# Eight squares with their own sums on ScalarE in the norm of K and Q

### What does this kernel compute?

```python
def rms_norm(x, gain):
    xf = x.astype(jnp.float32)
    y = xf * lax.rsqrt(jnp.mean(xf * xf, axis=-1, keepdims=True) + RMS_EPS)
    return (y * gain.astype(jnp.float32)).astype(x.dtype)

h = modulate(rms_norm(x, norm_mix[i]), shift1, scale1)
q, k, v = jnp.split(h @ w_qkv, 3, axis=-1)
q = rms_norm(q.reshape(B, S, DA_HEADS, 2, DA_HEAD_DIM), q_gain) * (DA_HEAD_DIM ** -0.5)   # DA_HEAD_DIM = 64
k = rms_norm(k.reshape(B, S, DA_HEADS, 2, DA_HEAD_DIM), k_gain)
v = v.reshape(B, S, DA_HEADS, 2 * DA_HEAD_DIM)
# ... differential attention, output projection, gated residual, squared-ReLU MLP
```

### Which lines change?

The one square of 512 columns becomes eight squares of 64 columns, each with `accum_out` into its column of `ms`. VectorE's `sums` goes, and with it its semaphore; what waited for the sum (the square root, and TensorE's fourth product after it) waits for the last square. The wait that keeps `ms` from being overwritten moves from VectorE to ScalarE. `sum_late` keeps its four blocks, in two pieces where there were three.

```diff
--- before.py
+++ after.py
@@ -347,7 +347,6 @@
         pend_ok = sem("pend_ok")
         whole_ok = sem("whole_ok")
         sq_ok = sem("sq_ok")
-        ss_ok = sem("ss_ok")
         sd_ok = sem("sd_ok")
         rs_ok = sem("rs_ok")
         kn_ok = sem("kn_ok")
@@ -607,11 +606,17 @@
 
                 def squares(u):
                     act.wait_ge(whole_ok, u.n + 1)
-                    nc.scalar.activation(ps[u.n % 4][:], kn[:], ACT.Square).then_inc(sq_ok, 1)
+                    if u.of_kind >= 2:
+                        act.wait_ge(kn_ok, u.of_kind - 1)
+                    for m in range(MAPS):
+                        at = slice(m * HD, (m + 1) * HD)
+                        a = nc.scalar.activation(ps[u.n % 4][:, at], kn[:, at], ACT.Square,
+                                                 accum_out=ms[:, u.of_kind % 2, m:m + 1])
+                    a.then_inc(sq_ok, 1)
 
                 def deviations(u):
                     at = u.of_kind % 2
-                    act.wait_ge(ss_ok, u.of_kind + 1)
+                    act.wait_ge(sq_ok, u.of_kind + 1)
                     nc.scalar.activation(ms[:, at], ms[:, at], ACT.Sqrt, bias=keep.eps[:], scale=1.0 / HD
                                          ).then_inc(sd_ok, 1)
 
@@ -811,13 +816,6 @@
                                                    scalar=root[:, at:at + 1], in1=shift_b[:], op0=ALU.mult, op1=ALU.add
                                                    ).then_inc(whole_ok, 1)
 
-                def sums(u):
-                    dve.wait_ge(sq_ok, u.of_kind + 1)
-                    if u.of_kind >= 2:
-                        dve.wait_ge(kn_ok, u.of_kind - 1)
-                    nc.vector.tensor_reduce(ms[:, u.of_kind % 2], ps[u.n % 4][:].rearrange("p (g d) -> p g d", d=HD),
-                                            mybir.AxisListType.X, ALU.add).then_inc(ss_ok, 1)
-
                 def root_of_sums(u):
                     dve.wait_ge(sd_ok, u.of_kind + 1)
                     nc.vector.reciprocal(ms[:, u.of_kind % 2], ms[:, u.of_kind % 2]).then_inc(rs_ok, 1)
@@ -912,9 +910,7 @@
                     if u.kind == "v":
                         sum_late(u, slice(0, DB))
                     else:
-                        sum_late(u, slice(0, 2))
-                        sums(u)
-                        sum_late(u, slice(2, 3))
+                        sum_late(u, slice(0, 3))
                         root_of_sums(u)
                         scaled(u)
                         sum_late(u, slice(3, HB))
@@ -1017,7 +1013,7 @@
                     elif before.kind == "v":
                         pe.wait_ge(whole_ok, before.n + 1)
                     else:
-                        pe.wait_ge(ss_ok, before.of_kind + 1)
+                        pe.wait_ge(sq_ok, before.of_kind + 1)
                     for d in range(DB):
                         if u.chunk == 0 and u.tile % GN == 0:
                             pe.wait_ge(hlo_ok, DB * (u.tile // GN) + d + 1)
```

### What does the profiler show before the change?

One profiled execution on the slowest core, in us unless ns is written; L12 is line 12 of the kernel. 1 busy time (PEld: TensorE's weight loads), 2 busy tenths in 40 slices (PEclk: granted clock), 3 DMA queues, 4 the chain that ended last, 5 costly groups with the idle time before them and its releaser, 6 DMA issues. The chain is left out here.

```text
span 860.8 us, 10478 instructions; the slowest of 8 cores (846.9 to 860.8 us)
## 1 busy us (share of the span) xinstructions
PE 798.9 (93%) x3972; PEld 645.5 (75%) x3972; DVE 531.4 (62%) x923; ACT 318.6 (37%) x501; POOL 52.9 (6%) x73
## 2 busy tenths in 40 slices
PE   4899796999999999988999978999999799999998
PEld 1778585788887888877888734656677799999997
DVE  3799675655687566877111176887858655555554
ACT  3644140322224222434100034765865544444441
POOL 0000200200002000030000000000212000000000
PEclk9878677789999999988999999999999999999999
DMA  8960815534427343171234198798645476656521
GB/s 260 305 217 30 258 60 147 184 121 135 144 88 224 108 134 98 38 219 35 64 79 167 44 278 288 226 294 293 236 164 182 132 213 196 193 187 190 184 79 50
DMA packets 89224, 140.80 MB, mean 164 GB/s; under 512 B 5588, under 2 KB 57893, under 8 KB 87077
## 3 DMA queue, kind: packets, MB, share of 16 engines
q1 hardware_dynamic: 80288, 108.03, 39.4%
q0 software_dynamic: 8640, 31.46, 11.4%
q10 hardware_dynamic: 246, 0.64, 0.2%
HBM read 121.03 MB, written 19.08 MB: 163 GB/s over the span
## 5 line engine op out<-in xcount | busy, mean ns | idle before, releaser
L1009 PE MATMUL ps_p<-w_hi,h_hi 128*128 128x512 f32 x544 | 229.3, 422 | 7.7 <-DVE w_lo L770 6.5
L1009 PE MATMUL ps_p<-w_lo,h_hi 128*128 128x512 f32 x544 | 223.3, 411 | 0.0
L1009 PE MATMUL ps_p<-w_hi,h_lo 128*128 128x512 f32 x544 | 223.3, 410 | 0.0
L1009 PEld LDWEIGHTS ps_p<-w_hi,h_hi 128*128 128x128 f32 x544 | 113.9, 209 | 29.3 <-issue 4.5
L1009 PEld LDWEIGHTS ps_p<-w_hi,h_lo 128*128 128x128 f32 x544 | 113.5, 209 | 22.3
L1009 PEld LDWEIGHTS ps_p<-w_lo,h_hi 128*128 128x128 f32 x544 | 113.9, 209 | 20.8 <-issue 0.5
L610 ACT ACTIVATE ps_p<-kn 128x512 f32<-128x512 f32 x36 | 21.7, 604 | 164.2 <-DVE kn L810 164.2
L1317 ACT ACTIVATE sc<-sc,low 128x2048 f32<-128x2048 f32 (+1 forms) x32 | 50.6, 1586 | 81.6 <-DVE low L1405 81.6
L1903 DVE TENSOR_TENSOR w_lo<-w_raw,w_hi 128x2048 fp32r<-128x2048 f32 x15 | 34.4, 2294 | 71.2 <-ACT w_hi L1871 71.2
L1941 PE MATMUL ps_h<-h_hi,w_hi 128*128 128x256 f32 x256 | 71.8, 280 | 1.8 <-PEq L1594 1.8
L1941 PE MATMUL ps_h<-h_lo,w_hi 128*128 128x256 f32 x256 | 71.7, 280 | 0.0
(11 more groups left out here) (197 smaller groups left out, 1198.2 us busy)
## 6 DMA issues: line engine op xcount, KB each, us to landing
w_raw<-in_mlp_w SPq DMA_DIRECT2D x32, 1024.0 KB, 6.7
ada_late<-in_w_ada POOLq DMA_DIRECT2D x16, 1024.0 KB, 6.5
bias<-bias_row SPq DMA_DIRECT2D x8, 2048.0 KB, 11.9
ada_early<-in_w_ada SPq DMA_DIRECT2D x8, 1024.0 KB, 13.4
k_t<-done SPq DMA_DIRECT2D x32, 256.0 KB, 2.3
k_keys<-k_t SPq DMA_DIRECT2D x32, 256.0 KB, 6.1
v_keys<-v SPq DMA_DIRECT2D x32, 256.0 KB, 7.0
v<-done SPq DMA_DIRECT2D x25, 256.0 KB, 2.4
```

What stands on the lines that cost most here:

```text
L1009: mm = nc.tensor.matmul(ps[u.n % 4][:], h[:, half, d, tokens], w[:, d], start=(d == 0 and k == 0), stop=(d == DB - 1 and k == 2))
```

### How long did it take before?

| | before |
|---|---|
| median time, us (3 runs) | 864.88 (863.28 to 927.13) |
| profiled execution: its own time, us | 862.53 |
| span of the slowest core (core 7), us | 860.8 |
| busy, TensorE / VectorE / ScalarE, us | 798.9 / 531.4 / 318.6 |
| 245 to 285 us: TensorE / VectorE / ScalarE busy of 40 us | 39.70 / 31.47 / 14.80 |
| 285 to 325 us: the same | 40.00 / 25.02 / 9.53 |
| 365 to 405 us: the same, granted clock | 32.40 / 29.87 / 15.43, 0.84 |
| 370 to 410 us: granted clock | 0.83 |
| the square, L610: count, mean ns | 36, 604 |
| the sum, L818: count, median ns | 36, 684 |

### What did the forecast say?

TensorE was taken to set the pace in K and Q units, with normalising beside it. Ordinary units 4 us, chunk changes 8 us and clock 3 us summed to +15 us: 880 us, range 869 to 902.

### What happened to the run time?

The kernel now needs 1.5% more time.

| | before | with the change |
|---|---|---|
| median of the comparison on one chip, us | 864.08 | 877.32 |
| ratio (95% interval) | | 1.0147 (1.0089 to 1.0205) |
| profiled execution: its own time / span of the slowest core, us | 862.53 / 860.8 | 874.70 / 872.6 |
| first to last scaling of `kn`, median of 8 cores, us | 233.5 | 244.5 |
| what TensorE stood waiting in it, 0.9 us of each behind its own matmuls, median of 8 cores, us | 8.4 | 17.3 |

The kernel became 1.5% slower (0.9 to 2.1%), about 12.7 us. Of these 11.0 us lie between the first and the last scaling of `kn`, the stage in which the change acts; the other 1.7 us are less than the interval of the ratio can tell from nothing.

What follows compares the result with a forecast made beforehand.

Steps and rivals of the forecast that it cites:

- ordinary K units: K units away from chunk changes: 0.3 us stall in every short unit, none in long ones, 14 x 0.3 = 4 us.
- the clock: Where chunks change: the granted clock, 0.83 there already, may stay low for one more stretch, 3 us.
- the changes of chunk: Units where chunks change: no slack, TensorE waits for kn and w_lo; four units at 2.1 us give 8 us.
- The cost of a map: ScalarE's 64-column square with accumulator read: read reached in about 0.25 us, 0.35 us a map, 2.8 us for eight.
- the root 1.9 us later: Normalising chain of a unit: the sqrt starts about 3.4 us after the first square, 1.9 us later than before.
- the copy of the earlier unit: ScalarE, behind the eight squares: about 0.6 us, formerly hidden behind VectorE's sum, now ahead of the sqrt.
- The wait for `w_lo`: At chunk changes: TensorE waits 3.7 us at once for w_lo, which VectorE makes behind the scaling; within the 8 us.
- The way to 905 us: Slower than 2% (0.40): 0.45 us a map, K units stall about 1 us, some 30 us, chunk changes 12 us more.

### Why was the prediction right in its sum and wrong in its terms?

The forecast was 880 us (869 to 902), most likely within 2% of before. Measured were 877.32 us, +1.5% (0.9 to 2.1%). The mechanism was right: the chain that normalises a K or Q unit runs beside TensorE's next product, the change makes it longer, and VectorE's freed time buys nothing. The sum of 15 us had three terms: 4 us for ordinary K units, which cost nothing; 3 us for the clock, which cost next to nothing; and 8 us for the changes of chunk, whose size came out by two errors. The stage measured +11.0 us.

**The cause.** The time from the first square to the square root grew from 1.4-1.5 to 2.49 us, and TensorE waits for the scaled `kn` and what stands behind it in VectorE's order. Its waits in the stage (from the first to the last scaling of `kn`, median of the cores) grew from 8.4 to 17.3 us and the stage from 233.5 to 244.5 us. That latency alone does it was shown by making the chain as long in the old kernel, with repeated squares of the old kind: 2.42 us, and a stage of 244.1 us. All kernels but the last one below fall in one order:

| kernel | square to root, us | stage, us | ratio |
|---|---|---|---|
| one square, one sum over all maps | 1.20 | 232.8 | 0.9968 |
| before | 1.38-1.52 | 233.5 | 1 |
| eight squares, sum on VectorE | 2.01 | 238.2 | 1.0072 |
| the change, copy of the earlier unit behind the root | 2.06 | 240.0 | 1.0074 |
| before, squares repeated | 2.42 | 244.1 | 1.0117 |
| the change | 2.49 | 244.5 | 1.0147 |
| the change, shift row made in VectorE's gap | as the change | 240.8 (238.6 to 239.7 on the four cores whose clock didn't fall early in the stage) | 1.0062 |

From 1.5 us on, a microsecond of chain costs about 11 us of stage (11.0 us for the 1.0 us that the change adds), though all 36 units have it: it is felt in about a third of them. The time from one `whole` (VectorE brings a unit to `kn`) to the next shows where, as the median of the cores (on cores 6 and 7 the first row was 70.9 and 70.3 us before, as their granted clock was 0.81 at its start):

| intervals between the 36 units | before, us | with the change, us |
|---|---|---|
| the first 11, ordinary K units | 67.3 | 67.3 |
| 5 around the end of the first K chunk | 31.9 | 36.5 |
| the next 11, ordinary K units | 67.3 | 67.3 |
| 8 around the end of the second K chunk and the Q chunk | 66.9 | 73.0 |

On core 3, 12 of these 13 intervals grew, by 0.5 to 1.1 us each. One shrank, by 1.0 us: there VectorE waits for a transfer (`ada_late`), 3.5 us before and 1.5 us with the change, and that took up the longer chain.

**The cost of a map (one 64-column square with its read): predicted 0.35 us, measured 0.24.** The prediction took the time to the read from a 1024-column activation of the attention and subtracted the streaming of the other columns, which left 0.25 us. A 64-column square reaches its read in 0.15 us. The prediction put the root 1.9 us later; it was 1.0 to 1.1. That the copy of the earlier unit would come onto the chain was right: 0.56 us from its start to the root's, and putting it behind the root made the chain 0.43 us shorter and took the ratio from 1.0147 to 1.0074.

The Trainium skill, "ScalarE: Activation LUTs", section "What ACT_TABLE_LOAD costs", states 186 ns + 0.833 ns a column for an ACTIVATE with immediate scale and bias, and 93 ns of overlap between neighbours: an estimate of 239 ns for 64 columns and 146 ns from start to start. The run with eight squares and no sums shows 209 ns and about 0.15 us, so the pace agrees and the single duration is shorter, and the measured one counts; the accumulator read adds 0.09 us to it here.

**The stall in ordinary K units: predicted 14 x 0.3 = 4 us, measured none.** The prediction set 1.9 us of longer chain against 1.62 us of slack in every second unit. The chain grew by 1.0 us there, and 0.65 us of slack is left, from the end of the scaling to the transposes; in the units between it is 1.1 us. The 22 intervals of the table that took as long as before show the same.

**The changes of chunk: predicted 4 units x 2.1 = 8 us, measured 8.4 us more waiting for `kn`, in eight places where there was one (core 3).** The size came out near by luck, from two errors. The growth per unit was half of what was said. And the prediction looked only at the units right at the change of chunk, with the split of the weights (the making of the low parts `w_lo`) behind them; it missed the two units near the end of each K chunk, the twelfth and thirteenth of sixteen, behind whose scaling VectorE makes the shift row. There VectorE went from 6.96 to 8.07 us a unit, against TensorE's 6.1. Before, the slack just covered that (0.12 us was left); with the change it didn't, and TensorE waited 0.7 us and then 1.9 us. With the shift row made one block at a time in eight units, where VectorE waits for the square root, these four waits of 4.8 us went away, the five intervals around the end of the first K chunk fell from 36.5 to 33.2 us, and the ratio fell to 1.0062 with the chain as long as ever.

**The clock: predicted 3 us, one more stretch; measured 1.4 us of slower matmuls on core 3, which cost next to nothing.** After the wait of 1.93 us the granted clock fell. Core 3, busy time of TensorE, its weight loads, VectorE, ScalarE and GpSimd by stretch (the last three numbers are the granted clock, the DMA share and GB/s), before and then with the change:

```profile
251.00:255.00 4.00, 4.00 (x23) 3.29 (x22) 3.46 (x9) 2.04 (x5) 0.88 (x1) 1.00 0.48 116
```

```profile
251.00:255.00 4.00, 3.98 (x16) 3.31 (x17) 2.34 (x5) 2.40 (x17) 0.88 (x1) 0.62 0.57 172
...
355.00:359.00 4.00, 4.00 (x20) 3.37 (x21) 0.75 (x1) 2.55 (x18) 0.00 (x0) 1.00 0.12 37
```

A clock of 0.62 is a mix of 2.4 and 1.2 GHz: seven matmuls started 0.43 us apart there, where they start 0.23 us apart at 2.4 GHz, which makes 7 x 0.20 = 1.4 us. After the wait of 1.47 us at the end of the second K chunk, shown by the last row, it did not fall. Nor did it on core 7 after the same wait as on core 3 (TensorE's rows, then the stretch behind the first of them):

```profile
254.12 0.66 PE L1041 MATMUL ps_q<-ident,kn 128*128 128x128 f32 x4 [1.95 <-DVE kn L826]
...
269.16 0.65 PE L1041 MATMUL ps_q<-ident,kn 128*128 128x128 f32 x4 [1.16 <-DVE kn L826]
```

```profile
254.00:258.00 4.00, 3.88 (x21) 3.39 (x22) 2.44 (x6) 2.30 (x17) 0.88 (x1) 1.00 0.49 123
```

And the stage wasn't shorter there: the five intervals around the end of this chunk are 36.5 us on core 3 and 36.3 us on core 7, the whole stage 244.5 and 244.9 us. VectorE with its split of the weights sets the pace behind this place, so a TensorE at full clock only waits for it, 1.16 us at 269.16 us. So the extra stretch was there, on seven of the eight cores, but only about 0.2 us of it reached the time.

**The wait for `w_lo`** grew by 1.0 us (3.8 to 4.8), as VectorE makes it behind the scaling; this was forecast within the 8 us. In all, on core 3 the waits grew by 8.6 us (8.4 for `kn`, 1.0 for `w_lo`, less 0.8 for the modulation sum `acc`). They aren't the whole 11.0 us of the stage, since slower matmuls and waits stand in for each other, as the two cores show; the intervals of VectorE above account for all of it but 0.4 us, which is the first and the last unit.

The way to 905 us needed 0.45 us a map, because short activations would not overlap their reads. They do overlap: the read starts 0.06 us before the activation of 0.21 us ends.

### What carries over to other kernels?

Work moved from one engine to another is paid by the latency that it adds to the chain, not by the time that it frees: here 0.69 us a unit came free on VectorE and became a wait for the root, and only what else stood in VectorE's order decided where 1.0 us more of chain was felt. So look for the slack unit by unit, and most of all in the units behind which an engine that takes its work in order has something extra to do: the ordinary units kept 0.65 and 1.1 us of slack by turns, while one of the units with the shift row had only 0.12 us before the change. And before an accumulated sum is split by group, count the groups: with one sum over the row the same move cost nothing (0.9968, 0.9929 to 1.0006), with eight it cost 1.5%.

### What did the runs show of the hardware that was not expected?

- A square of 128x64 on ScalarE took 209 ns by itself and 0.15 us from start to start; with an accumulator read behind it 0.24 us. Eight of 64 columns took 1.25 us without sums and 1.93 us with them, where one of 512 took 0.60 us, and 0.63 us up to the next instruction with one sum.
- The reads, at 187 ns each in the profile, add only 0.09 us each to ScalarE's pace. The busy time of the groups (60.1 + 53.8 us) counts that overlap twice: the 36 sets of eight took 36 x 1.93 = 69 us.
- After the same wait of TensorE (1.93 us on core 3, 1.95 us on core 7, at the same place of the program) the granted clock of the next 4 us was 0.62 on one core and 1.00 on the other.
- A granted clock below 1.00 isn't always a mix of 2.4 and 1.2 GHz. Before the change it was a steady 0.81 on core 7 from 170 to 190 us, with one matmul of 512 columns every 0.26 us, where they start 0.23 us apart at 1.00 and 0.43 us apart at 1.2 GHz.
